# Weights in one ring of 128 blocks, staged x kept in its slots, and x on one queue, in a macaron layer on eight cores

## What was changed

Each staged chunk of x that is still in its slot after the squares is scaled from there, without a second load, and the scaling and the matmuls that read it begin with these chunks. Weights go into one ring of 128 blocks of 128 columns; each load is one column of 8 blocks (11 for the down projection), up to 16 loads are counted by semaphores of their own, and a load waits for the last user of the blocks that it overwrites. At the start, all of tile 0's x goes through SyncE's queue, ScalarE runs one Square ahead of all (its table), VectorE squares chunks 0, 1, 2, 3, 4 and 6 instead of 4 to 7, and 20 warming matmuls stand between the copies where 24 did. Some figures of the scheduler change too.

```diff
+RING = 128
-NW = 8
+NW = 16
-DVE_SQ = (4, 5, 6, 7)
+DVE_SQ = (0, 1, 2, 3, 4, 6)
...
+    SPARE = {("x", _t): 10.0 for _t in range(2, NT)}
...
+def kept(t, k):
+    return k >= KC - STG_SLOTS[t]
+
+def scale_order(q):
+    t, w = UNITS[q]
+    first = KC - STG_SLOTS[t] if w == 1 and t >= 2 else 0
+    return [(first + k) % KC for k in range(KC)]
 def stg_count():
-    return [(t, p, k) for t in range(2, NT) for p in range(2) for k in range(KC)]
+    return [(t, p, k) for t in range(2, NT) for p in range(2) for k in range(KC) if p == 0 or not kept(t, k)]
...
+    place, freed_by, pos, held = [], [], 0, [None] * RING
+    for n, (_, _, nb) in enumerate(loads):
+        if pos + nb > RING:
+            pos = 0
+        place.append(pos)
+        olds = [m for m in held[pos:pos + nb] if m is not None]
+        freed_by.append(max(olds, default=None))
+        assert n < NW or freed_by[n] >= n - NW
+        held[pos:pos + nb] = [n] * nb
+        pos += nb
...
-        wslot = [sb("wslot%d" % i, [128, 2048], BF16) for i in range(NW)]
+        wring = sb("wring", [128, RING * 128], BF16)
...
-            for k in range(0, KC, 2):
+            for k, n in ((0, 7), (2, 6), (4, 5), (6, 2)):
                 pe.wait_ge(*done("pu", 0, k))
-                warm(6)
+                warm(n)
...
-                for k in range(nk):
+                order = scale_order(ev[1]) if kind in ("gate", "up") else list(range(nk))
+                for k in order:
...
         def scalar_program(act):
-            act.dma_start(out=h_pair(0, 1), in_=pair(x_d, 0, 1)).then_inc(s_hx[1], 16)
             act.dma_start(out=vecs[:], in_=vecs_d[:]).then_inc(s_vecs, 16)
-            act.dma_start(out=h_pair(0, 3), in_=pair(x_d, 0, 3)).then_inc(s_hx[3], 16)
+            act.wait_ge(s_init, 1)
+            act.activation(out=tiny[:], in_=ones[:, 0:1], func=AF.Square).then_inc(s_tiny, 1)
...
         def gpsimd_program(pool):
-            for n, (key, _) in enumerate(loads):
+            for n, (key, b0, nb) in enumerate(loads):
                 if n == 0:
                     pool.wait_ge(s_hx[0], 16)
-                if n == 1:
+                if n == 2:
                     pool.wait_ge(s_hx[2], 16)
-                if n == 2:
+                if n == 4:
                     pool.wait_ge(s_hx[3], 16)
-                if n >= NW:
-                    pool.wait_ge(*done(*last_group[n - NW]))
-                a, ne = SLAB_O[key], SLAB_N[key]
-                pool.dma_start(out=wslot[n % NW][:, 0:ne], in_=w_d[:, a:a + ne]).then_inc(s_w[n % NW], 16)
+                if freed_by[n] is not None:
+                    pool.wait_ge(*done(*last_group[freed_by[n]]))
+                a, ne, r = SLAB_O[key] + b0 * 128, nb * 128, place[n] * 128
+                pool.dma_start(out=wring[:, r:r + ne], in_=w_d[:, a:a + ne]).then_inc(s_w[n % NW], 16)
```

More of the change, by code:

```diff
@@ L164 @@
     LOAD = 1.28
+    SPARE = {("x", _t): 10.0 for _t in range(2, NT)}
     EARLY = {("W", 3): 0.7}
     TABLE = {"silu": "sigmoid", "aact": "sigmoid", "tha": "sigmoid", "thb": "sigmoid", "thc": "sigmoid",
-             "ln": "log", "ex": "log", "yln": "log", "yex": "log", "yld": "log", "wld": "log"}
+             "ln": "log", "ex": "log", "yln": "log", "yex": "log", "yld": "log", "wld": "log", "xld": "log"}
     def __init__(self):
@@ L257, in ready @@
             return None
-        return max([self.since(groups[0])] + [self.since(ev) - 3.45 * n for n, ev in enumerate(groups)])
+        r = max([self.since(groups[0])] + [self.since(ev) - 3.45 * n for n, ev in enumerate(groups)])
+        return r + self.SPARE.get(groups[0][1:], 0.0) if groups[0][0] == "st" else r
     def pe_choice(self):
@@ L397, in stage_before @@
     n = p * KC + k - STG_SLOTS[t]
-    return (t, n // KC, n % KC) if n >= 0 else None
+    if n < 0:
+        return None
+    return (t, p, n % KC)
 def stage_slot(t, p, k):
@@ L437, in last_scale @@
         q = QOF[t, 1 if kind == "x" else 2]
-        return [("uf", q, KC - 1)] + ([("rm", q, KC - 1)] if q in PRE else [])
+        return [("uf", q, scale_order(q)[-1])] + ([("rm", q, KC - 1)] if q in PRE else [])
     return [("um", t, KC - 1) if kind == "M" else ("fin", t, KC - 1)]
@@ L465, in norm @@
         for k in range(1, ns):
-            o.add("dve", ("sum", n, t, k), dve_us(t), [square(n, t, k), ("sq", n, t, 0) if k == 1 else ("sum", n, t, k - 1)], prio)
+            o.add("dve", ("sum", n, t, k), dve_us(t), [square(n, t, k), square(n, t, 0) if k == 1 else ("sum", n, t, k - 1)], prio)
         o.add("dve", ("lo", n, t), dve_us(t), [("sum", n, t, ns - 1)], prio, ring="fs", until=("st", n, t))
@@ L477, in ffn @@
         for f in range(FC):
-            need = [("pu" if pre and f == 0 else "uf", q, k) for k in range(KC)] if f == 0 or (pre and f == FH) else []
+            need = [("pu" if pre and f == 0 else "uf", q, k) for k in scale_order(q)] if f == 0 or (pre and f == FH) else []
             o.add("pe", ("gate", q, f), pe_ns(16, t), need)
@@ L565, in x_norm @@
             for p in range(2):
+                if p and kept(t, k):
+                    continue
                 old = stage_before(t, p, k)
@@ L571, in x_norm @@
                     need.append(("ln", "x", t))
-                o.add("sp", ("xs", t, p, k), 4.0, need)
+                o.add("sp", ("xs", t, p, k), 14.0 if t == 2 and p == 0 else 4.0, need)
         if t > 1:
-            norm("x", t, lambda k: ("xs", t, 0, k), 4, [("uf", q, KC - 1)])
+            norm("x", t, lambda k: ("xs", t, 0, k), 4, [("uf", q, scale_order(q)[-1])])
         for k in range(KC):
-            o.add("dve", ("uf", q + 1, k), fma_us(t), [("ex", "x", t), ("xs", t, 1, k) if t > 1 else None, prev], 3)
+            o.add("dve", ("uf", q + 1, k), fma_us(t), [("ex", "x", t), ("xs", t, int(not kept(t, k)), k) if t > 1 else None, prev],
+                  3 + 0.01 * scale_order(q + 1).index(k))
         for c in range(4):
@@ L674, in make_order @@
     for c in range(4):
-        o.add("sp", ("hx", 0, c), 3.3)
+        o.add("sp", ("hx", 0, c), 0.6 + 1.5 * c)
     if 0 in PRE:
@@ L679, in make_order @@
     norm("x", 0, lambda k: ("hx", 0, k // 2), 0)
+    o.add("act", ("xld", 0), 0.2, [square("x", 0, KC - 1)], -1)
     for k in range(KC):
@@ L797, in build @@
         if ev[0] not in ("st", "yst"):
[L798 to L801, removed]
+            (key, b0), tag = slab_key(ev), LQ if ev[0] == "dh" else ev[1]
+            if (key, b0, tag) not in number:
+                number[key, b0, tag] = len(loads)
+                loads.append((key, b0, FH if key[0] == "dn" else KC))
                 last_group.append(ev)
-            load_of[ev] = number[key, tag]
+            load_of[ev] = number[key, b0, tag]
             last_group[load_of[ev]] = ev
+    place, freed_by, pos, held = [], [], 0, [None] * RING
[8 more added lines that the diff above has]
+        pos += nb
     nc = bass.Bass("TRN2", target_bir_lowering=False)
@@ L847, in build @@
         s_init = sem("init_done")
+        s_tiny = sem("table_there")
         def done(*ev):
@@ L997, in tensor_program @@
                 pe.wait_ge(s_w[nl % NW], 16 * (nl // NW + 1))
-                w, b0 = wslot[nl % NW], slab_key(ev)[1]
+                w, b0 = wring, place[nl]
                 if kind == "dh":
@@ L1002, in tensor_program @@
                     for k in range(FH):
-                        last = pe.matmul(ps[:, h * BANK:h * BANK + n], lhsT=w[:, k * 128:(k + 1) * 128],
+                        last = pe.matmul(ps[:, h * BANK:h * BANK + n], lhsT=w[:, (b0 + k) * 128:(b0 + k + 1) * 128],
                                          rhs=half(a_f(k, t), h), start=(k == 0), stop=(k == FH - 1))
@@ L1040, in tensor_program @@
                         last = pe.matmul(ps[:, h * BANK:h * BANK + n], lhsT=lhs, rhs=rhs[:, h * n:(h + 1) * n],
-                                         start=(k == 0), stop=(k == nk - 1))
+                                         start=(k == order[0]), stop=(k == order[-1]))
                 last.then_inc(s_step[kind], 1)
         def scalar_program(act):
-            act.dma_start(out=h_pair(0, 1), in_=pair(x_d, 0, 1)).then_inc(s_hx[1], 16)
             act.dma_start(out=vecs[:], in_=vecs_d[:]).then_inc(s_vecs, 16)
-            act.dma_start(out=h_pair(0, 3), in_=pair(x_d, 0, 3)).then_inc(s_hx[3], 16)
+            act.wait_ge(s_init, 1)
+            act.activation(out=tiny[:], in_=ones[:, 0:1], func=AF.Square).then_inc(s_tiny, 1)
             for ev in act_seq:
@@ L1073, in scalar_program @@
                                    scale=vcol((V_FFN1 if w == 1 else V_FFN2) + k)).then_inc(mine, 1)
-                elif kind in ("yld", "wld"):
+                elif kind in ("yld", "wld", "xld"):
+                    if kind == "xld":
+                        act.wait_ge(s_tiny, 1)
                     act.activation(out=tiny[:], in_=ones[:, 0:1], func=AF.Ln, bias=EPS, scale=1.0).then_inc(mine, 1)
@@ L1326, in vector_program @@
                     x = hT[:, k, 0:TL[t]]
```

(13 more changed lines are left out.)

## The program it belongs to

```python
u = rmsnorm(h, ffn1_norm)
h = h + 0.5 * ((silu(u @ w_gate1) * (u @ w_up1)) @ w_down1)
u = rmsnorm(h, mix_norm)
a_val, a_gate, b_B, b_C, b_x, g_a, g_b = split(u @ w_in)
a = causal_depthwise_conv(a_val * sigmoid(a_gate), 31 taps) + bias
y_a = silu(layernorm(a)) @ a_w_out
y_b = (b_B * causal_depthwise_conv(b_C * b_x, 3 taps)) @ b_w_out
h = h + (sigmoid(g_a) * y_a + sigmoid(g_b) * y_b) @ w_o
u = rmsnorm(h, ffn2_norm)
h = h + 0.5 * ((silu(u @ w_gate2) * (u @ w_up2)) @ w_down2)
return rmsnorm(h, final_norm)
```

## Baseline

| what | value |
|---|---|
| time, three runs | 3163.41 us median (3015.73 to 3326.57) |
| the profiled execution's own time | 3017.08 us |
| its span, slowest core | 3015.5 us |
| spans of the eight cores | 3008.6 to 3015.5 us |
| VectorE busy | 2393.9 us (79%) |
| ScalarE busy | 762.3 us (25%) |
| GpSimd busy | 317.0 us (11%) |
| queue of the weight loads | 86400 packets, 277.91 MB, 60.6% of 16 engines' span |
| queue of x, h and the output | 24224 packets, 90.84 MB, 10.5% |

### Profiler output for the unedited kernel

One profiled execution on the slowest core, in us unless ns is written; L12 is line 12 of the kernel. 1 busy time (PEld: TensorE's weight loads), 2 busy tenths in 40 slices (PEclk: granted clock), 3 DMA queues, 4 the chain that ended last, 5 costly groups with the idle time before them and its releaser, 6 DMA issues.

```text
span 3015.5 us, 47323 instructions; the slowest of 8 cores (3008.6 to 3015.5 us)
## 1 busy us (share of the span) xinstructions
PE 2981.5 (99%) x17146; PEld 1677.8 (56%) x17146; DVE 2393.9 (79%) x2477; ACT 762.3 (25%) x998; POOL 317.0 (11%) x604
## 2 busy tenths in 40 slices
PE   8999999999999999999999999999999999999998
PEld 6755567675444444444444444445764445457776
DVE  4579995899999538999987427999998259999443
ACT  3221233412113314112123214112123121124313
POOL 1101011111001000000001100001111000011110
PEclk9999999999999999999999999999999999999999
DMA  9985499989648677548757667456986564649974
GB/s 180 166 179 97 77 170 164 182 135 201 88 67 136 92 141 139 86 71 158 147 75 130 97 121 150 73 85 103 197 144 96 96 118 72 100 72 170 164 115 96
DMA packets 111537, 373.12 MB, mean 124 GB/s; under 512 B 11856, under 2 KB 14032, under 8 KB 111312
## 3 DMA queue, kind: packets, MB, share of 16 engines
q0 software_dynamic: 86400, 277.91, 60.6%
q1 hardware_dynamic: 24224, 90.84, 10.5%
q10 hardware_dynamic: 688, 1.35, 0.2%
HBM read 614.37 MB, written 33.55 MB: 215 GB/s over the span
## 4 chain that ended last, share of the span: by engine, by line
PE 92%; DVE 3%; issue 2%; DMA 1%; ACT 1%; DVEq 0%; ACTq 0%; SPq 0%
PE ps L1040 91%; PE ps L992 1%; DVE acc L1384 1%; DMA region<-xT 1%; DMA hT<-h 0%; DMA vecs_sb<-vecs 0%; DVE uT L1368 0%; DVE ff L1454 0%; PE ps L957 0%; PE ps L1003 0%; DVE region L1444 0%; DVE region L1460 0%; ACT fs L1125 0%; ACT L1134 0%; DVE abuf L1375 0%
## 5 line engine op out<-in xcount | busy, mean ns | idle before, releaser
L1040 PE MATMUL ps<-uT,wslot 128*128 128x480 bf16 (+2 forms) x11168 | 1971.9, 338 | 5.7 <-DVE abuf L1375 5.1
L1040 PEld LDWEIGHTS ps<-uT,wslot 128*128 128x128 bf16 x11168 | 1093.3, 98 | 864.8 <-issue 8.7
L1384 DVE SCALAR_TENSOR_TENSOR acc<-abuf,vecs_sb,acc 128x960 f32<-128x960 f32 (+2 forms) x1200 | 1221.4, 1066 | 13.3 <-ACT acc L1170 1.3
L1040 PE MATMUL ps<-region,wslot 128*128 128x480 bf16 (+2 forms) x4072 | 718.5, 337 | 1.1 <-DVE region L1460 1.1
L1504 POOL DMA_DIRECT2D wslot<-wpack x600 | 316.8, 528 | 2663.4 <-PE ps L1040 2628.4
L1040 PEld LDWEIGHTS ps<-region,wslot 128*128 128x128 bf16 x4072 | 398.4, 98 | 311.2 <-issue 1.4
L1062 ACT ACTIVATE ff<-ps 128x960 f32<-128x960 f32 (+2 forms) x198 | 172.6, 872 | 848.5 <-PE ps L1040 848.4
L1254 DVE TENSOR_TENSOR region<-ff,ps 128x960 bf16<-128x960 f32 (+2 forms) x220 | 220.5, 1003 | 88.1 <-PE ps L1040 88.0
L1040 PE MATMUL ps<-acc,wslot 128*128 128x480 bf16 (+2 forms) x1632 | 276.8, 328 | 0.9 <-ACT acc L1072 0.5
L1040 PEld LDWEIGHTS ps<-acc,wslot 128*128 128x128 bf16 x1632 | 159.2, 98 | 111.9 <-issue 2.8
L1334 DVE TENSOR_TENSOR rs<-rs,fs 128x960 f32<-128x960 f32 (+2 forms) x122 | 125.4, 1028 | 41.1 <-ACT fs L1125 40.9
(11 more groups left out here) (90 smaller groups left out, 927.6 us busy)
## 6 DMA issues: line engine op xcount, KB each, us to landing
wslot<-wpack POOLq DMA_DIRECT2D x400, 512.0 KB, 6.7
wslot<-wpack POOLq DMA_DIRECT2D x160, 352.0 KB, 5.2
region<-xT SPq DMA_DIRECT2D x32, 480.0 KB, 11.0
hT<-xT SPq DMA_DIRECT2D x12, 960.0 KB, 22.3
h<-hT SPq DMA_DIRECT2D x12, 960.0 KB, 9.1
hT<-h SPq DMA_DIRECT2D x12, 960.0 KB, 7.0
outT<-hT SPq DMA_DIRECT2D x12, 960.0 KB, 14.6
wslot<-wpack POOLq DMA_DIRECT2D x40, 256.0 KB, 6.1
```

The source lines that it names most:

```text
L1040: last = pe.matmul(ps[:, h * BANK:h * BANK + n], lhsT=lhs, rhs=rhs[:, h * n:(h + 1) * n], start=(k == 0), stop=(k == nk - 1))
L1384: dve.scalar_tensor_tensor(out=a, in0=ab_at(m, j, k, TL[m]), scalar=vcol(V_ADW + j * CA + k), in1=a, op0=ALU.mult, op1=ALU.add).then_inc(m ...
```

## A guess before measuring

The prediction took TensorE as the bound almost everywhere; about 4 us at the start, most of 3.3 us at tile 2 and perhaps 1 us at tiles 3 and 4, some 8 in all, turn 3017 into 3009 us, range 2994 to 3028.

## On the chip

New time over old: 0.9973, so close to no change.

| | before | changed |
|---|---|---|
| time, all 13 runs each, median | 3019.61 us | 3009.81 us |
| lowest | 3013.66 us | 3007.54 us |
| profiled execution: time, span of the slowest core | 3017.08, 3015.5 us | 3009.81, 3008.3 us |
| spans of the cores | 3008.6 to 3015.5 us | 3002.4 to 3008.3 us |

The ratio is 0.9973, with a 95% interval of 0.9963 to 0.9984. Executions in which the cores of one die had a lower clock are left out of this ratio and of the medians of the experiments; they occur with every kernel here.

The account below looks back on a forecast made before the run.

Parts of the forecast that it names:

- Its frame: Whole kernel: TensorE bounds it almost everywhere, busy 2981.5 of 3015.5 us; only some 34 us, 1.1%, can be won.
- the sum: Whole kernel: gains at the start and at the hand-overs between tiles make some 8 us, 3017 to about 3009 us.
- The step that saw about 4 us at the start: Kernel start: table load (1.28 us), two squares and four warming matmuls come off one path, if x lands no later.
- The predicted items: Kernel start: the table load (1.28 us), two squares, and four warming matmuls of about 0.2 to 0.33 us.
- The step that saw 3.3 us at the hand-over to tile 2: 545 to 575 us: keeping five of eight staged chunks drops second loads on full DMA engines, winning most of 3.3 us.
- The row: Profile window 545 to 575 us, hand-over to tile 2: TensorE busy 26.74 of 30 us, DMA engines full (1.02).
- The 1 us allowed for tiles 3 and 4: Hand-overs to tiles 3 and 4: kept chunks of x win perhaps 1 us more.
- The step against: Weight loads: about 1,000 issues instead of 600, rows half as long, while DMA engines are at 1.04 at the narrow tile.
- the slow case: Tiles 0 and 4: weights fall some 10% behind over parts of roughly 800 us, near 3080 us; over 2% slower 0.05.

## Review

### Why the prediction came out

The prediction was 3009 us, and 3009.81 was measured. Its frame held: TensorE is busy for 99% of the span, and from 600 to 2900 us it is busy for 2293 us before and after.

The main cause of the gain is the start: the matmuls of the layers begin 5.8 us earlier on the mean of the cores. With the old start put back alone the kernel took 3010.9 us, where two kernels with the new start and the ring, each with one other part of the change put back, took 3007.2 and 3006.9 and the kernel before 3013.3 on the same chip; so the new start is worth 3.7 to 4.0 of 6.1 to 6.4 us. The second cause is the weight ring: with the weights back in eight slots alone the kernel took 3009.7 us, 2.5 to 2.8 us more than those two. The ring brings the first matmul about 1.4 us forward, as with slots the first loads or the last chunk of x land later, and it takes away waits of 1.4 to 5.0 us a core around the hand-over to tile 2; with the early start up to 2.2 us are given back to late weights. A kernel with the new start and the weight ring alone, without the kept chunks and the new matmul order, had a ratio of 0.9975 (0.9962 to 0.9988) to the kernel before; the whole change has 0.9973 (0.9963 to 0.9984). On the two slowest cores of the profiled executions the shares stand the other way, 3.5 us up to 125 us and 5.2 us from there to 700, because that core of the kernel before was one of the three that waited at the hand-over itself.

That the sum came within 1 us is in part luck: it counted the ring only as a risk, and the gain that it put down to the kept chunks came through the ring.

The step that saw about 4 us at the start was right in kind, and too small for the first matmul. It summed a table load, two squares and four warming matmuls on ScalarE's path, and took only care that x should not land later. What was left out is that the vectors, without which ScalarE cannot begin, landed at 12.3 us behind two chunks of x, and that tile 0's first two chunks landed at 10.3; with the vectors ahead and x in order of use, ScalarE's copies began at 6.70. With this new arrival alone the first matmul stood at 17.7 us on the mean, against 22.05 before and 16.27 with the whole change: 4.3 of 5.8 us. The predicted items are the other 1.4 us, and 2.1 us that every core loses behind the start where they are missing.

The step that saw 3.3 us at the hand-over to tile 2 and named the second load of staged x was right in place and size, and its cause was not the one that the change removed. TensorE is now busy for 30.00 of 30 us there, where it was for 26.74. But with all second loads put back the kernel took 3007.2 us, and TensorE did not wait. The row had been read too fast: TensorE waited for the sum of squares, which needs the first loads, and the scaling reads the second loads only 100 us later. The second loads could at most have slowed the last first loads, beside which they were under way, and in slots they may have: the last first load took 10.5 to 19.4 us in the kernel before, 11.1 to 15.5 with slots and without second loads, and 9.2 to 11.6 with the ring, with second loads or without. How much they added in the kernel before stays open, as slots were not run with the second loads and all else as changed.

By these runs what took the wait away is the ring. While the DMA engines are full, loads of 16 blocks let h land in 12.8 to 14.4 us and x in 18.3 to 21.4; the ring's loads of 8 blocks let them land in 9.9 to 11.1 and 11.8 to 16.3. With the weights in slots again and everything else changed, 0.4 to 1.1 us of wait for tile 0's norm came back on six cores; the wait for tile 2's squares did not, but there the matmul stands at 583 to 587 us, some 13 us later than in the kernel before. This agrees with what the Trainium skill states in "DMA: Bandwidth & Descriptors", section "Queues, rings and completion order": each engine takes turns between the queues that have work, a whole packet at a time. By that rule, smaller packets of weights let SyncE's transfers come to their turns sooner; the packets of the weight queue in the profile went from 3.2 to 1.9 KB (277.91 MB in 86400, 277.94 MB in 144000), but that packets are the reason is argued, not shown. Whether it is the size of a load alone, or also that the ring holds 128 blocks in stages where the slots held 88 (8 of 11), was not tried.

The 1 us allowed for tiles 3 and 4 did not come: nothing moved after 700 us on the cores compared. The later place of the sum-of-squares matmul, which the prediction did not weigh, gave nothing that can be measured either: with the old order of the matmuls put back alone, the kernel took 3006.9 us.

The step against, that weights in smaller pieces might fall behind at the narrow tile, was right in kind: 7.0% more engine time per byte, and 0.9 to 2.2 us of waits for weights in the profiled execution, not the 10% over hundreds of microseconds of the slow case. With the old start and the ring there were no such waits between 20 and 150 us, and none with the new start and slots. In three more profiled executions with new start and ring, on the chips of the experiments, these waits were 0 to 1.2 us. They need a matmul that starts early while the engines are full; whether the smaller size alone then makes the difference stays open, as the kernel with slots also starts 1.4 us later.

### What to carry to other kernels

When a wait stands on a full DMA, look up which transfer it needs before crediting the removal of another one: here the loads that were removed fed a scaling 100 us later. Loads on a busy queue have a second price beside bytes: here, cutting the bulk loads in half and keeping them in one ring cost 7.0% more engine time per byte and made the few urgent transfers on the other queue land 3 to 6 us sooner; with the earlier landing of the first weights that was worth 2.5 to 2.8 us. At the start of a kernel, order transfers by first use, the small vector that everything waits for ahead of all.

### What the runs showed of the hardware

A short wait of TensorE cost more than its length: behind 3.26 us of idle the granted clock was 0.50, the lower of its two levels (1.2 and 2.4 GHz), from 572.9 to 576.3 us, and 1.7 us of work were lost on top. At the start of the kernel with weights in slots, one core's TensorE stood still for 4.00 us ahead of the last two warming matmuls; the granted clock of 18 to 23 us was then 0.50, the lower level, and the first 16 matmuls took 4.04 us, where they took 2.12 on five of the other cores.
